# Small power tables of a state-space layer stored group by group, lags innermost

### What is the reference?

```python
dt = jnp.exp(log_dt)[:, None]
mag = jnp.exp(lr * dt)
lb_re, lb_im = mag * jnp.cos(li * dt), mag * jnp.sin(li * dt)   # one complex factor per group and state
bb = coef * b                                                     # (group, state, channel), complex
bu = jnp.einsum('blgc,gpc->blgp', uf, bb)
x[t] = lb * x[t - 1] + bu[t]                                      # associative scan over t
y = einsum('blgp,gcp->blgc', x_re, c_re) - einsum('blgp,gcp->blgc', x_im, c_im) + d_skip * uf
```

### Which lines change?

The two tables change their axis order: `power` from (part, lag, group) to (part, group, lag), `power_neg` from (lag, group) to (group, lag). Every producer on POOL and every reader on DVE indexes the same values in the new places. No instruction is added or removed, and no element count changes. In `source_of_v` the lag is the innermost axis of the operation; in `output_weights` the channel is innermost and the table is repeated along it.

```diff
-        power = sb("power", [P, 2, CHUNK + 1, GP])
-        power_neg = sb("power_neg", [P, CHUNK, GP])
+        power = sb("power", [P, 2, GP, CHUNK + 1])
+        power_neg = sb("power_neg", [P, GP, CHUNK])
...
-            pr, pi = (power[:, i, 0:CHUNK, gs].rearrange("p j g -> p g j").unsqueeze(2).broadcast_to([P, GH, CH, CHUNK])
-                      for i in range(2))
+            pr, pi = (power[:, i, gs, 0:CHUNK].unsqueeze(2).broadcast_to([P, GH, CH, CHUNK]) for i in range(2))
...
-            spread = lambda v: v.rearrange("p l g -> p g l").unsqueeze(3).broadcast_to([P, GH, CHUNK, CH])
+            spread = lambda v: v.unsqueeze(3).broadcast_to([P, GH, CHUNK, CH])
...
-            pr, pi, ni = (spread(v[:, :, gs]) for v in (power[:, 0, 1:, :], power[:, 1, 1:, :], power_neg))
+            pr, pi, ni = (spread(v[:, gs, :]) for v in (power[:, 0, :, 1:], power[:, 1, :, 1:], power_neg))
...
-                a_r, a_i = power[:, 0, 1:n + 1, :], power[:, 1, 1:n + 1, :]
-                b_r, b_i = (power[:, i, n, :].unsqueeze(1).broadcast_to([P, n, GP]) for i in range(2))
-                o_r, o_i = (power[:, i, n + 1:2 * n + 1, :] for i in range(2))
+                a_r, a_i = power[:, 0, :, 1:n + 1], power[:, 1, :, 1:n + 1]
+                b_r, b_i = (power[:, i, :, n:n + 1].broadcast_to([P, GP, n]) for i in range(2))
+                o_r, o_i = (power[:, i, :, n + 1:2 * n + 1] for i in range(2))
...
-            link(G.tensor_tensor(power_neg[:], power[:, 1, 1:, :], power[:, 1, 1:, :], ALU.subtract))
-            G.tensor_tensor(power_neg[:], power_neg[:], power[:, 1, 1:, :], ALU.subtract)
+            link(G.tensor_tensor(power_neg[:], power[:, 1, :, 1:], power[:, 1, :, 1:], ALU.subtract))
+            G.tensor_tensor(power_neg[:], power_neg[:], power[:, 1, :, 1:], ALU.subtract)
```

More of the change, by code:

```diff
@@ L454, in _ @@
             link(G.tensor_tensor(lb_i, mag, sin_t, ALU.mult))
[L455 to L458, removed]
+            G.memset(power[:, 0, :, 0], 1.0)
+            G.memset(power[:, 1, :, 0], 0.0)
+            G.tensor_copy(power[:, 0, :, 1], lb_r)
+            G.tensor_copy(power[:, 1, :, 1], lb_i)
             link(G.tensor_tensor(n1, lb_r, ones[:, 0:GP], ALU.subtract))
@@ L468, in _ @@
             for n in (1, 2, 4):
-                a_r, a_i = power[:, 0, 1:n + 1, :], power[:, 1, 1:n + 1, :]
-                b_r, b_i = (power[:, i, n, :].unsqueeze(1).broadcast_to([P, n, GP]) for i in range(2))
-                o_r, o_i = (power[:, i, n + 1:2 * n + 1, :] for i in range(2))
-                t1, t2 = (bb_part[i].rearrange("p g h -> p (g h)")[:, 0:GP * n].rearrange("p (n g) -> p n g", n=n)
+                a_r, a_i = power[:, 0, :, 1:n + 1], power[:, 1, :, 1:n + 1]
+                b_r, b_i = (power[:, i, :, n:n + 1].broadcast_to([P, GP, n]) for i in range(2))
+                o_r, o_i = (power[:, i, :, n + 1:2 * n + 1] for i in range(2))
+                t1, t2 = (bb_part[i].rearrange("p g h -> p (g h)")[:, 0:GP * n].rearrange("p (g n) -> p g n", n=n)
                           for i in range(2))
```

### What did one profiled run look like?

The page is one execution under the profiler, slowest core; times in us unless marked ns, Lnnn a source line. Parts: engine busy times, 40 slices in busy tenths (PEclk is TensorE's granted clock), DMA queues, the critical chain, the costliest instruction groups (busy, mean ns, idle before and its releaser), DMA issues.

```text
span 326.5 us, 6128 instructions; the slowest of 8 cores (321.3 to 326.5 us)
## 1 busy us (share of the span) xinstructions
PE 286.8 (88%) x2412; PEld 163.3 (50%) x2412; DVE 223.5 (68%) x512; ACT 113.7 (35%) x353; POOL 58.3 (18%) x90
## 2 busy tenths in 40 slices
PE   6579999996149969998999978999999999999990
PEld 6544444575045723344645323475565665666660
DVE  4769999999998499999999584937512415418210
ACT  3562443520851025431643432512232422425000
POOL 5019980000010045193731000000000000000000
PEclk9877999999756997999999999799999999999996
DMA  8989999377979949638499997699999999999001
GB/s 204 323 276 343 333 335 337 127 238 171 371 232 235 305 129 210 234 123 268 115 316 317 344 343 267 223 321 333 337 312 328 341 353 345 341 337 350 36 2 32
DMA packets 14018, 85.63 MB, mean 262 GB/s; under 512 B 2915, under 2 KB 3715, under 8 KB 6245
## 3 DMA queue, kind: packets, MB, share of 16 engines
q1 hardware_dynamic: 13205, 84.18, 80.2%
q10 hardware_dynamic: 784, 1.05, 0.9%
HBM read 83.28 MB, written 1.95 MB: 261 GB/s over the span
## 4 chain that ended last, share of the span: by engine, by line
PE 43%; DVE 31%; DMA 16%; SPq 4%; issue 3%; ACT 1%; DVEq 0%
PE bank L1545 12%; DMA ada_ring<-in_w_ada 9%; PE bank L1301 6%; PE bank L1555 6%; PE bank L1606 6%; DVE acc L898 4%; SPq L314 4%; DMA stat<-in_pos_cols 4%; DMA r_x<-in_x_win 3%; PE bank L1164 2%; PE bank L1364 1%; PE bank L1534 1%; DVE r_c L269 1%; PE bank L1461 1%; DVE r_c L266 1%
## 5 line engine op out<-in xcount | busy, mean ns | idle before, releaser
L1301 PE MATMUL bank<-ring,hn_t 128*128 128x512 f32 x128 | 62.8, 640 | 0.0
L898 DVE SCALAR_TENSOR_TENSOR acc<-ada_ring,silu_c,acc 128x1024 f32<-128x1024 f32 x28 | 39.1, 1395 | 5.1 <-DMA ada_ring<-in_w_ada 4.3
L1301 PEld LDWEIGHTS bank<-ring,hn_t 128*128 128x128 f32 x128 | 25.0, 205 | 34.5 <-issue 34.3
L1143 DVE SCALAR_TENSOR_TENSOR r_t<-bank,vec_cols,r_t 128x64 f32<-128x64 f32 x44 | 12.2, 277 | 39.2 <-ACT r_t L764 39.2
L1216 PE MATMUL bank<-ring,hn_t 128*128 128x512 f32 x64 | 31.6, 621 | 1.9 <-DMA ring<-in_w_in 1.9
L755 ACT ACTIVATE r_c<-bank 128x256 f32<-128x256 f32 x22 | 7.2, 377 | 35.0 <-PE bank L1534 22.5
L1545 PE MATMUL bank<-ring,r_p 128*64 128x256 f32 x160 | 18.5, 382 | 0.0
L1216 PEld LDWEIGHTS bank<-ring,hn_t 128*128 128x128 f32 x64 | 11.4, 197 | 11.9 <-issue 8.6
L1164 PEld LDWEIGHTS bank<-ident,r_x 128*128 128x128 f32 (+2 forms) x96 | 10.8, 177 | 12.7 <-ACT r_x L703 7.0
L1164 PE MATMUL bank<-ident,r_x 128*128 128x128 f32 (+2 forms) x96 | 13.5, 293 | 3.3 <-ACT r_x L703 3.3
L764 ACT ACTIVATE r_t<-bank,vec_cols 128x64 f32<-128x64 f32 x44 | 14.1, 406 | 0.0
(11 more groups left out here) (349 smaller groups left out, 568.8 us busy)
## 6 DMA issues: line engine op xcount, KB each, us to landing
ada_ring<-in_w_ada SPq DMA_DIRECT2D x16, 1024.0 KB, 9.1
ring<-in_w_up SPq DMA_DIRECT2D x10, 1024.0 KB, 17.3
ring<-in_w_in SPq DMA_DIRECT2D x9, 1024.0 KB, 13.3
ring<-in_w_ada SPq DMA_DIRECT2D x8, 1024.0 KB, 15.6
r_v<-in_w_up SPq DMA_DIRECT2D x2, 2048.0 KB, 18.9
r_x<-in_x_win SPq DMA_DIRECT2D x4, 512.0 KB, 7.6
r_x<-lag_dram SPq DMA_DIRECT2D x1, 2048.0 KB, 14.8
ring<-in_w_out SPq DMA_DIRECT2D x2, 1024.0 KB, 10.5
```

The costliest lines, as they stand in the source:

```text
L898: ins = V.scalar_tensor_tensor(dst, rows[:, k, :], by, dst, ALU.mult, ALU.add)
L1143: link(V.scalar_tensor_tensor(dst, src[:, 1:OWN + 1], vec_cols[:, C_W1 + f:C_W1 + f + 1], dst, ALU.mult, ALU.add))
L1301: ins = T.matmul(dst[:], hn_t[:, k, t * P:(t + 1) * P], wk[:, k, :], start=(k == 0), stop=(k == KD - 1))
```

### How fast was the old version?

| | before |
|---|---|
| time, median of 2 runs | 331.23 us (329.53 to 332.93) |
| the profiled execution's own time | 328.32 us |
| its span, slowest core (core 4) | 326.5 us (cores 321.3 to 326.5) |
| PE busy | 286.8 us (88%) |
| DVE busy | 223.5 us (68%) |
| ACT busy | 113.7 us (35%) |
| POOL busy | 58.3 us (18%) |
| DMA | 85.63 MB, mean 262 GB/s |
| chain that ended last, by engine | PE 43%, DVE 31%, DMA 16% |

### What was expected?

The prediction took an unbroken chain of waits on DVE from 39 to 94 us as the bound. Of DVE's 6.8 us, 3.2 to 4 us reach the end, less DMA crowding: 331.2 - 3.7 = 327.5 us, range 323.5 to 331.

### What happened to the run time?

Change in run time: -1.8%.

The changed kernel took 324.32 us (median; 323.0 to 326.12), the kernel before 329.85 us (329.26 to 332.93) on the same chip. The ratio is 0.9819 with a 95% interval of 0.9791 to 0.9848, so about 329.85 x 0.0181 = 6.0 us less. The ratio compares only executions in the faster of two states that the chip shows, so it differs a little from the ratio of the medians, by which it is 5.5 us. The forecast had been 3.7 us less, from the 331.23 us known then. In its profiled execution the changed kernel's slowest core, core 2, had a span of 322.5 us against 326.5 us on core 4 before.

What follows compares the result with a forecast made beforehand.

Steps and rivals of the forecast that it cites:

- The cause: `source_of_v` on DVE: eight multiplies stepping over 16 table elements, two shown at 2112 and 2030 ns, come down to 1220 ns.
- DVE's gain: Eight multiplies of `source_of_v`: 8 x (2071 - 1220) ns = 6.8 us, not all of it reaching the end.
- the bound of 3.2 to 4 us on what gets past PE: PE's turn of u, at 95.43 us, also needs ACT until 92.27 us: only 3.2 us earlier, perhaps 4.
- 0.8 us more for SP's order: Store of u, issued by SP behind a load waiting for DVE, may move a little: perhaps 4 us instead of 3.2.
- No cost in `output_weights` or on POOL: `output_weights` keeps its innermost repeat, so nothing expected there; POOL's small table instructions may shift by tenths.
- The slower case: POOL's scattered table writes delay DVE's multiplies while loads bunch up: about 334 us; slower by over 2% had chance 0.03.

### Why was the prediction right in kind and too small?

**The cause was right.** The forecast said that the eight multiplies of `source_of_v` on DVE, which read the table 16 elements apart, would come down to the 1220 ns of a multiply whose innermost read is a repeat. The profile shows 1.22 to 1.23 us where POOL is quiet, against 1.88 to 1.92 us before. With only those eight reads put back to a step of 16, the rest as changed, the kernel took 337.0 us against 336.55 us for the kernel before (ratio 1.0017, 0.9989 to 1.0045): all of the gain was gone. This is the main cause of the 6.0 us: DVE's stretch from the first multiply to the late modulation fell from 21.3 to 15.6 us, and PE, which had stood idle for 9.61 us at the end of that work to wait for DVE, got its data 6.1 us earlier (0.4 us because DVE also started earlier). On the average of the eight profiled cores the lead was 5.9 us there and 5.4 us in the span; the stretch behind it took 229.8 us before and 230.4 us after, so neither PE's clock nor a later stage added to the gain.

**DVE's gain was slightly oversized.** It was put at 8 x (2071 - 1220) ns = 6.8 us and came to 5.7. The weights are made in two halves of four multiplies each. Those of the first half ran at 1.30 to 1.63 us, while POOL was at work too; in the second half, without POOL, all four reached 1.22 us.

**The step that failed is the bound of 3.2 to 4 us on what gets past PE.** PE's turn of u (it flips the projected input after its trip through DRAM) is where the whole of DVE's gain could first get through. The forecast said that this turn also needs ACT, which regroups u when it is back and would be ready at 92.27 us whatever DVE did, since the trip "begins with the projection on PE". It allowed 0.8 us more for SP's order and carried 3.7 us to the end. In fact the turn moved by 6.1 us, from 95.43 to 89.31 us, ACT's regrouping by 5.0 us, and the kernel gained 6.0 us. The stores of u stand in SP's order behind a 1 MB load that waits for DVE. Before, both went out together at 63 us, and the stores were done 9.8 us later; with DVE ahead the load left 4.5 us before the stores, these started 2.0 us earlier and were done in 7.6 us. Two runs showed the coupling. With SP made to send that load directly ahead of the stores again, stores to reload took 9.1 to 11.6 us in place of 4.8 to 8.1, and four cores' PE waited for ACT until 90.75 to 92.24 us. With load and stores held back for the third tile of u, PE waited up to 7.11 us for ACT, and the ratio to the kernel before was 0.993 (0.9889 to 0.9971) in place of 0.982 on another chip: about 2.4 us of gain left in place of 6.0. In single profiles on one chip the mean span was 332.2 us with the old reads, 326.3 us with reads at a step of 2, as fast as the changed ones, and 329.7 us with the changed reads and the trip held: 3.4 of 5.9 us went with the trip. So more than half of the gain hung on the trip moving along. Where the rest came from stays open.

**The bound was also read from one core.** On core 4, the slowest, ACT's regrouping started at 82.59 us; on the eight cores of the same execution it started between 76.8 and 83.9 us. ACT was ready 2.2 to 6.6 us ahead of PE's turn, and on five of the eight by more than 4 us, against the 3.2 us of the core that the bound was read from. After the change the regrouping started between 75.1 and 78.3 us on all eight.

**No cost in `output_weights` or on POOL, as said.** `output_weights` stayed at 1218 ns per multiply. POOL's final two instructions on the powers took 0.35 and 0.32 us in place of 0.34 and 0.50, and DVE's multiplies began at 39.06 us in place of 39.47. The slower case, in which POOL's scattered writes hold DVE up, did not come.

**Starting point.** The 331.23 us used for the sum was the median of two executions; with more it was 329.85 us. That made the predicted 327.5 us higher by 1.4 us than the same argument would have given.

### What carries over to other kernels?

When a small table is read many times in a wide operation, lay it out for the reader whose innermost axis walks it; here the few small instructions that write it hardly changed. Interleaved pairs (a step of 2 f32) cost as little as a dense table here, quads (a step of 4) as much as a step of 16. Before calling a second path a bound, follow it back through the issuing queue, since a store behind a load that waits for the engine you are speeding up will move along with it; and look at that path on every core.

### What did the runs show of the hardware?

A 128x1024 f32 multiply on DVE, with one source repeated along the innermost axis and the other walking a table, took 1.22 to 1.23 us at a step of 1 element, 1.23 to 1.24 us at a step of 2, 2.00 to 2.04 us at 4 and 1.90 us at 16, each read in the second half, away from POOL's work. The cost is a cliff and not a slope: 16 is no dearer than 4. Steps of 3 and of 5 to 15 were not run.

While POOL was at work, the same multiplies were slower: 1.30 to 1.63 us in place of 1.22 at a step of 1, and 1.52 to 1.66 us in place of 1.23 at a step of 2 on the cores where POOL's copies fell beside them.

The Trainium skill, "SBUF — State Buffer", section "Door 1: The DMA port swizzle", says that SBUF has 16-byte lines and that an engine needs at least two accesses to a line to stream at full rate. The cliff between 8 and 16 bytes agrees with that. The same place gives "4 fp32" as how far one can stride for free, and there the measured 2.00 us decides against it. The Trainium skill, "Vector Engine (DVE) Microarchitecture Reference", section 5.2, says that a port keeps its full rate only with runs of at least two adjacent 4-byte words. By that, a step of 2 should have been slow, and the 1.24 us here differs from it.

The four stores of u, 1 MB in all, took 4.8 to 8.1 us from first issue to the reload that waits for them when the last 1 MB load had gone out 4 us or more earlier, and 9.1 to 11.6 us with that load issued 0.4 us ahead of them. The cores of the kernel before show both in one execution: 8.8 to 11.2 us on the seven where the load went out 0.4 us ahead, 5.6 us on the one where it went out 2.2 us ahead.
